# Token factors of the input norm: spread by two DMAs through DRAM, and used a unit later

**Trace summary.** One profiled execution on the slowest core, in us unless ns is written; L12 is line 12 of the kernel. 1 busy time (PEld: TensorE's weight loads), 2 busy tenths in 40 slices (PEclk: granted clock), 3 DMA queues, 4 the chain that ended last, 5 costly groups with the idle time before them and its releaser, 6 DMA issues.

```text
span 887.5 us, 12929 instructions; the slowest of 8 cores (879.9 to 887.5 us)
## 1 busy us (share of the span) xinstructions
PE 858.2 (97%) x4732; PEld 737.0 (83%) x4732; DVE 626.4 (71%) x1128; ACT 510.0 (57%) x755; POOL 279.5 (31%) x334
## 2 busy tenths in 40 slices
PE   6899999989999999999999999999999998999996
PEld 4678888868888888888887889898898988999884
DVE  4769988548876757876759858757964837666565
ACT  6575656467555767555656554556366435445474
POOL 2537871001220000320126618824961880000001
PEclk9999999999999999999999999999999999999998
DMA  8854447785446584443473653582465244585651
GB/s 261 252 179 173 145 143 237 210 267 186 143 151 223 167 265 159 172 143 119 144 225 96 208 203 100 167 284 85 142 219 174 96 143 143 168 268 174 190 185 73
DMA packets 50895, 157.14 MB, mean 177 GB/s; under 512 B 4848, under 2 KB 13456, under 8 KB 50832
## 3 DMA queue, kind: packets, MB, share of 16 engines
q1 hardware_dynamic: 48480, 148.94, 52.0%
q10 hardware_dynamic: 2352, 7.37, 2.7%
HBM read 144.72 MB, written 11.57 MB: 176 GB/s over the span
## 4 chain that ended last, share of the span: by engine, by line
PE 82%; DMA 7%; DVE 4%; ACT 3%; issue 2%; POOL 1%; SPq 1%; ACTq 0%; DVEq 0%
PE bank L1408 24%; PE bank L1410 24%; PE bank L1409 24%; DMA lo_scratch<-w_lo 4%; PE bank L1553 3%; PE bank L1614 1%; PE bank L1587 1%; DMA xin<-in_x 1%; DMA xrows<-in_x 1%; DVE m L1237 1%; DMA w_again<-in_units 1%; PE bank L1507 1%; PE bank L1508 1%; POOL w_lo L738 1%; DVE conv_out L1167 1%
## 5 line engine op out<-in xcount | busy, mean ns | idle before, releaser
L1408 PE MATMUL bank<-h_hi,w_hi 128*128 128x512 f32 (+2 forms) x920 | 337.4, 367 | 3.9 <-DVE pf L1303 2.5
L1410 PE MATMUL bank<-h_hi,w_lo 128*128 128x512 f32 (+2 forms) x920 | 330.6, 359 | 0.0
L1409 PE MATMUL bank<-h_lo,w_hi 128*128 128x512 f32 (+2 forms) x920 | 330.1, 359 | 0.0
L738 POOL TENSOR_TENSOR w_lo<-w_raw,w_hi 128x256 fp32r<-128x256 f32 x272 | 231.8, 884 | 218.5 <-ACT w_hi L784 218.1
L1408 PEld LDWEIGHTS bank<-h_hi,w_hi 128*128 128x128 f32 x920 | 175.2, 190 | 28.6 <-DVE pf L1303 3.0
L1410 PEld LDWEIGHTS bank<-h_hi,w_lo 128*128 128x128 f32 x920 | 175.1, 190 | 26.1
L1409 PEld LDWEIGHTS bank<-h_lo,w_hi 128*128 128x128 f32 x920 | 175.2, 190 | 22.8
L1167 DVE SCALAR_TENSOR_TENSOR conv_out<-cbuf,par,conv_out 128x512 f32<-128x512 f32 x160 | 128.0, 800 | 83.6 <-ACT conv_out L873 78.5
L784 ACT ACTIVATE w_hi<-w_raw 128x1024 fp32r<-128x1024 f32 x114 | 119.8, 1057 | 64.6 <-DMA w_raw<-in_units 64.2
L747 POOL TENSOR_TENSOR h_lo<-xch,h_hi 128x256 fp32r<-128x256 f32 x48 | 42.5, 904 | 236.2 <-ACT h_hi L819 236.2
L879 ACT ACTIVATE conv_out<-conv_out,par 128x512 f32<-128x512 f32 x80 | 57.7, 722 | 80.0 <-DVE conv_out L1171 79.8
(11 more groups left out here) (235 smaller groups left out, 1282.8 us busy)
## 6 DMA issues: line engine op xcount, KB each, us to landing
w_raw<-in_units SPq DMA_DIRECT2D x114, 512.0 KB, 3.8
w_again<-in_units SPq DMA_DIRECT2D x60, 512.0 KB, 3.8
w_lo<-lo_scratch SPq DMA_DIRECT2D x60, 512.0 KB, 5.0
lo_scratch<-w_lo SPq DMA_DIRECT2D x20, 512.0 KB, 5.8
xch<-in_x_channels SPq DMA_DIRECT2D x12, 512.0 KB, 10.7
xrows<-in_x ACTq DMA_DIRECT2D x12, 512.0 KB, 7.0
m<-acs_scratch SPq DMA_DIRECT2D x8, 512.0 KB, 7.6
xin<-in_x SPq DMA_DIRECT2D x4, 512.0 KB, 6.4
```

The costliest lines, as they stand in the source:

```text
L738: last = pool.tensor_tensor(w_lo[s][:, part], w_raw[s][:, part], w_hi[s][:, part].bitcast(F32), ALU.subtract)
L1408: pe.matmul(dst, lh, rh, start=start, stop=False)
L1409: pe.matmul(dst, lh, rl, start=False, stop=False)
L1410: return pe.matmul(dst, ll, rh, start=False, stop=stop)
```

**Timings so far.**

| what | value |
|---|---|
| time, median of 3 (lowest to highest) | 890.76 us (889.88 to 891.25) |
| profiled execution: its own time | not given apart from the three above |
| profiled execution: span of the slowest core (core 1) | 887.5 us |
| spans of the eight cores | 879.9 to 887.5 us |
| TensorE busy | 858.2 us (97%) |
| VectorE busy | 626.4 us (71%) |
| ScalarE busy | 510.0 us (57%) |
| GpSimd busy | 279.5 us (31%) |
| transfers of 512 KB on ScalarE's queue (`xrows`), issue to landing | 7.0 us median |
| chain that ended last | TensorE 82%, DMA 7%, VectorE 4%, ScalarE 3% |

**Task.**

```python
def rms_norm(x, g):
    xf = x.astype(jnp.float32)
    y = xf * lax.rsqrt(jnp.mean(xf * xf, axis=-1, keepdims=True) + EPS)
    return (y * g.astype(jnp.float32)).astype(x.dtype)

# x: 2048 tokens x 1024 channels
h = rms_norm(x, norm_g[i])
proj = h @ w_in[i]
z, xbc, dt_raw, u, z_pool, g_a, g_b = jnp.split(proj, split_idx, axis=-1)
xbc = jax.nn.silu(causal_depthwise_conv(xbc, conv_w[i], conv_b[i]))
dt = jax.nn.softplus(dt_raw + dt_bias[i])
...  # chunked scan over all tokens, gate, pooling branch, merge, final norm
```

**Change tried.** For blocks 1 to 3, the factors (one number for each token, four columns on 128 partitions) are no longer turned into four diagonal matrices and multiplied by a matrix of ones into PSUM. They are written to DRAM by a DMA that ScalarE issues, and read back by a second one that gives every partition all 512 of them. They arrive in the order (token, chunk), so the normalising product reads them with a stride of four elements. The two DMAs stand a unit apart; the normalising of the eight channel tiles begins at `s[7]` in place of `s[6]`, and the product for dt moves from the end of unit 14 to right behind the matmuls of unit 15.

```diff
--- before.py
+++ after.py
@@ -76,7 +76,6 @@
 STATE_BANK = (4, 5)
 Y_OFF_BANK = (4, 5)
 X_BANKS = tuple(range(KT))
-SPREAD_BANK = 6
 DT_BANK = 7
 SUM_TO_END, SUM_PARTS, SUM_OWN = 256, 384, 448
 Z_BANK = (6, 7)
@@ -124,12 +123,13 @@
         put(s[0], ("x_rows", b, 0), ("x_rows", b, 1))
         put_before(s[2], ("x_square", b, 0), ("x_rows", b, 2), ("x_square", b, 1), ("x_rows", b, 3))
         put_before(s[3], ("x_square", b, 2), ("x_square", b, 3))
-        put_before(s[4], ("x_root", b), ("x_diagonal", b))
-        put_before(s[5], ("x_spread", b))
+        put_before(s[4], ("x_root", b), ("x_factor", b))
+        put_before(s[5], ("x_rows_out", b))
+        put_before(s[6], ("x_spread", b))
         for k in range(KT):
-            put_before(s[6 + k], ("x_norm", b, k))
-            put(s[6 + k], ("x_parts", b, k))
-        put(s[14], ("dt_mm", b))
+            put_before(s[7 + k], ("x_norm", b, k))
+            put(s[7 + k], ("x_parts", b, k))
+        put_before(s[15], ("dt_mm", b))
         put(s[15], ("dt_abs", b))
         put_before(s[16], ("dt_series", b))
         put_before(s[18], ("dt_sum", b), ("dt_weight", b))
@@ -442,6 +442,7 @@
         KEPT = [s for s in UNITS if kept(s)]
         lo_dram = nc.dram_tensor("lo_scratch", (len(KEPT), P, UW), F32).ap()
         acs_dram = nc.dram_tensor("acs_scratch", (HEADS, OWN), F32).ap()
+        factor_dram = nc.dram_tensor("factor_scratch", (NB, P, NC), F32).ap()
 
         def semaphore(name):
             return ctx.enter_context(nc.semaphore(name))
@@ -467,6 +468,8 @@
                      for s in range(RING)]
         x_in = [sig(f"x_in{c}", BLOCKS, 16) for c in range(NC)]
         acs_out = semaphore("acs_out")
+        factor_out = sig("factor_out", stages("x_rows_out"), 16)
+        factor_in = sig("factor_in", stages("x_spread"), 16)
         rows_in = [sig(f"rows_in{s}", GS[s::2], 16 * OC) for s in range(2)]
         mix_in = sig("mix_in", GS, 16)
         x2_in = semaphore("x2_in")
@@ -518,7 +521,7 @@
 
         vector_link = semaphore("vector_link")
         wdt_full = semaphore("wdt_full")
-        x_diagonal = sig("x_diagonal", stages("x_diagonal"))
+        x_factor = sig("x_factor", stages("x_factor"))
         x_normed = sig("x_normed", stages("x_norm"))
         x_meansq = sig("x_meansq", stages("x_root"))
         x_scaled = sig("x_scaled", stages("x_scale"))
@@ -563,7 +566,6 @@
 
         unit_done = sig("unit_done", UNITS)
         x_psum = sig("x_psum", stages("x_tr"))
-        spread_psum = sig("spread_psum", stages("x_spread"))
         dt_psum = sig("dt_psum", BLOCKS)
         dt_tok = sig("dt_tok", BLOCKS)
         sums_psum = sig("sums_psum", BLOCKS)
@@ -803,6 +805,18 @@
                     elif b > 1:
                         act.wait_ge(squares.sem, squares.at(b - 1, c + 2))
                     act.dma_start(xrows[c % 2][:], xb[b, c]).then_inc(rows_x_in[c % 2].sem, 16)
+                elif kind == "x_rows_out":
+
+                    b, = args
+                    act.wait_ge(x_factor.sem, x_factor.at(b))
+                    act.dma_start(factor_dram[b], rqx[:]).then_inc(factor_out.sem, 16)
+                elif kind == "x_spread":
+
+                    b, = args
+                    act.wait_ge(factor_out.sem, factor_out.at(b))
+                    if b > 1:
+                        act.wait_ge(x_normed.sem, x_normed.at(b - 1, KT - 1))
+                    act.dma_start(spread[:], factor_dram[b].partition_broadcast(P)).then_inc(factor_in.sem, 16)
                 elif kind == "x_root":
                     part = slice(args[1], args[1] + 1) if args[0] == 0 else slice(0, NC)
                     act.wait_ge(x_meansq.sem, x_meansq.at(*args))
@@ -1088,20 +1102,21 @@
                     dve.scalar_tensor_tensor(h_lo[b % 2][:, k], bank[X_BANKS[k]][:], ng[:, k:k + 1],
                                              h_hi[b % 2][:, k].bitcast(F32), ALU.mult, ALU.subtract)\
                         .then_inc(first_lo.sem, 1)
-                elif kind == "x_diagonal":
+                elif kind == "x_factor":
 
                     b, = args
                     dve.wait_ge(x_root.sem, x_root.at(b))
-                    link(dve.reciprocal(rqx[:], rrx[:]))
-                    for c in range(NC):
-                        last = dve.tensor_scalar(spread[:, chunk(c)], ident[:], rqx[:, c:c + 1], None, ALU.mult)
-                    last.then_inc(x_diagonal.sem, 1)
+                    if b > 1:
+                        dve.wait_ge(factor_out.sem, factor_out.at(b - 1))
+                    dve.reciprocal(rqx[:], rrx[:]).then_inc(x_factor.sem, 1)
                 elif kind == "x_norm":
                     b, k = args
                     c = k * NC // KT
-                    dve.wait_ge(spread_psum.sem, spread_psum.at(b))
+                    dve.wait_ge(factor_in.sem, factor_in.at(b))
                     dve.wait_ge(x_in[c].sem, x_in[c].at(b))
-                    dve.scalar_tensor_tensor(xch[:, k], xch[:, k], ng[:, k:k + 1], bank[SPREAD_BANK][:],
+                    by_token = xch[:, k].rearrange("p (c t) -> p c t", c=NC)
+                    factors = spread[:].rearrange("p (t c) -> p c t", c=NC)
+                    dve.scalar_tensor_tensor(by_token, by_token, ng[:, k:k + 1], factors,
                                              ALU.mult, ALU.mult).then_inc(x_normed.sem, 1)
 
 
@@ -1490,13 +1505,6 @@
                         last = pe.transpose(bank[X_BANKS[k]][:, chunk(c)], xin[:, c, k * P:(k + 1) * P], ident[:])
                         if c == NC - 1:
                             last.then_inc(x_psum.sem, 1)
-                elif kind == "x_spread":
-                    b, = args
-                    if b > 1:
-                        pe.wait_ge(x_normed.sem, x_normed.at(b - 1, KT - 1))
-                    pe.wait_ge(x_diagonal.sem, x_diagonal.at(b))
-                    pe.matmul(bank[SPREAD_BANK][:], ones[:], spread[:], start=True, stop=True)\
-                        .then_inc(spread_psum.sem, 1)
                 elif kind == "dt_mm":
                     b, = args
                     if b == 0:
```

**Estimate beforehand.** TensorE was taken to set the pace in blocks 0 to 2, other engines' time mostly hidden. Terms: -2.6 + 1.0 + 1.5 - 1.5 = -1.6 us, about 889.2 us, range 886.0 to 892.5.

**Effect.** Slower: a run takes 0.71% more time than it did.

| kernel | ratio to the kernel before | 95% interval |
|---|---|---|
| the change | 1.0071 | 1.0051 to 1.0090 |

The kernel before took 889.88 us (median of 7 runs, 889.22 to 891.25). The ratio makes that 6.3 us more (0.0071 x 889.88), 896.2 us. The median over all seven runs of the change is 911.03 us, because in four of them two to four cores ran at a lower granted clock; the ratio is that of its other three runs, 895.34 to 896.77 us. The forecast was 889.2 us.

A forecast was written before the change was run, and what follows sets the result against it.

The forecast's parts named there:

- The matmuls that spread the factors go, 2.6 us less: Blocks 1 to 3, TensorE: three pairs of factor-spreading matmuls vanish, 0.86 us on the chain each time, so 2.6 us less.
- The latency of the two DMAs is hidden: The two new transfers, issued a unit (about 5.9 us) apart with normalising a unit later, were expected to cost no time.
- TensorE waits for the copy of the dt rows, 1.0 us: Transposes right after the dt product: TensorE waits for ACT's copy of it, 0.35 us three times, 1.0 us more.
- The slow product, 3 us on VectorE, of which 1.5 us reach TensorE: Block 1, normalising product with factors in SBUF: six of eight slow by 0.5 us, 3 us; 1.5 reach the dt product.
- The serial chain of scratch stores starts earlier and relieves the wait at 181 us, 1.5 us: The unit releasing the store-and-reload chain now precedes the dt product, easing TensorE's 2.42 us wait at 181 us: 1.5 us less.
- The strongest way to a slower end: Eight contended, strided products delay the last channel tile's split by 5 us; TensorE stands at the dt product; 893.5 us.

**Why the prediction was wrong.**

The change made the kernel slower by 0.71% (6.3 us, interval 0.51% to 0.90%), and one cause made it so. The product that normalises the activations read its 512 factors from PSUM in plain order and took 0.73 us. Since the change it reads them from SBUF with a step of four elements, and takes 1.14 us beside an idle GpSimd and 1.62 us in block 1, where GpSimd is busy. VectorE had almost no time to spare in that block, so the eighth channel tile came late and TensorE stood 4.5 us at the product with the dt weights, and then ran at half its clock, for 5.5 us on core 5. With all of the change kept and only the factors copied into PSUM ahead of the product, the kernel was 0.32% faster than before (ratio 0.9968, 0.9954 to 0.9983).

Point by point, as the forecast of 889.2 us had it:

- **The matmuls that spread the factors go, 2.6 us less.** No run undoes this alone, but two bracket it: the new schedule with matmuls and diagonals gave a ratio of 0.9988 (0.9979 to 0.9998), the new schedule with DMAs and the factors in PSUM 0.9968 (0.9954 to 0.9983). The difference is 1.8 us, with intervals that overlap. It is less than 2.6 us, and the traces show where the rest can have gone: without the first of the three pairs of matmuls TensorE reaches the next transposition early and waits 0.8 us there for ScalarE, at about 63 us, on seven of the eight cores of the change and on none of the kernel before. So the first pair had been nearly free. Consistent in size, not shown by itself.
- **The latency of the two DMAs is hidden.** Right. They took 4.1 to 9.6 us to land on core 5, and VectorE waited for them once, 0.6 us.
- **TensorE waits for the copy of the dt rows, 1.0 us.** Right in kind, smaller: three waits of 0.24 us, 0.7 us. The new schedule brought a second wait that the forecast did not have: 1.0 us for VectorE's `xdd_lo` at about 160 us, on every core of the change.
- **The slow product, 3 us on VectorE, of which 1.5 us reach TensorE.** This is the step that failed, by its size. The forecast priced the contention with GpSimd and got it nearly right (0.5 us for six of eight; measured 0.48 us at the middle). It gave the step of four no price of its own in the sum, and that was another 0.40 us for each product: with plain order in SBUF the product took 0.74 us beside an idle GpSimd. Together 8 x 0.89 = 7.1 us of VectorE, not 3. And it let half of the delay vanish, though VectorE was already busy for 24.5 of each 25 us from 75 to 125 us. On core 5, 4.5 us reached TensorE at the dt product and 1.2 us at a wait for `xdd_lo` before it (a low part that VectorE forms for the state's matmuls), and the clock, which the forecast did not count, took 2.6 us more. The sum 4.5 + 1.2 + 2.6 = 8.3 us stands where the forecast had 1.5.
- **The serial chain of scratch stores starts earlier and relieves the wait at 181 us, 1.5 us.** Right in its mechanism. With the new schedule alone, matmuls and diagonals kept, TensorE was busy for 20.00 of 20 us from 170 to 190 us on all eight cores; before, core 1 reached 17.24. That kernel had a ratio of 0.9988 although it had the short waits of the new order as well. Core 1 gained more than the wait: the clock no longer fell behind it, and 95 matmuls started in those 20 us in place of 72 (4.8 us of work). Five of the eight cores had no loss there to win back, so the size for the slowest core is not shown by itself.
- **The strongest way to a slower end.** It was named: all eight products contended and stepping, the last split 5 us late, TensorE standing at the dt product, 893.5 us. (With 5 in place of 1.5 us the forecast's own sum gives 892.7 us; where the other 0.8 us come from the forecast does not say.) The mechanism came true, and it had been given too small a chance. Its time fell 2.7 us short of 896.2 us. It had not counted the fall of the clock (1.6 to 2.6 us on cores 2 to 7) nor the two waits for `xdd_lo`; that the 2.7 us are so near to the price of the clock is luck.

The terms as measured on core 5, in us: -2.6 (matmuls) + 4.5 (wait at the dt product) + 2.6 (clock) + 0.7 (dt rows) + 2.2 (waits for `xdd_lo`, 1.2 and 1.0) + 1.2 (waits for `conv_out`, 1.5 against 0.3) = 8.6. A wait is counted from the end of the matmul ahead of it, 0.39 us after its start, where the next one would have started after 0.23 us; for eight more waits this is an estimated 8 x 0.16 = 1.3 us, together 9.9. TensorE's transpositions of the dt rows (ScalarE's copies of the dt product), from the first in block 0 to the last in block 3's preparation, give the whole on a core. The rows have the least, middle and greatest duration in ns, then the first and the last start in us. Core 5 before and after, then core 4 before and after:

```profile
L1514 PE MATMUL bank<-ident,dt_rows x16: 221/223/277, 37.4 to 403.2; 64*128 64x64 f32 x16
```

```profile
L1522 PE MATMUL bank<-ident,dt_rows x16: 221/223/272, 37.6 to 413.7; 64*128 64x64 f32 x16
```

```profile
L1514 PE MATMUL bank<-ident,dt_rows x16: 221/223/277, 36.9 to 408.0; 64*128 64x64 f32 x16
```

```profile
L1522 PE MATMUL bank<-ident,dt_rows x16: 221/223/272, 38.3 to 412.1; 64*128 64x64 f32 x16
```

Core 5 took 376.1 us in place of 365.8, 10.3 us more. Core 4, which in the kernel before had waited at 178 and 195 us, took only 2.7 us more. Over cores 2 to 7 it was 2.7 to 10.3 us more, 7.3 us in the mean. The time is that of the slowest core, which is not always the same one, and it rose by 6.3 us; how that number splits into the terms is not shown.

The step of four and the second SBUF operand both count. With the factors in SBUF in plain order, put there by a copy of ScalarE, the product took 1.22 us in block 1, TensorE waited 2.0 to 3.1 us at the dt product, its clock fell behind that wait on two of the eight cores, and the ratio was 1.0005 (0.9990 to 1.0020). So contention alone ate the whole gain, and the step made a loss of it. The Trainium skill, "SBUF — State Buffer", section "Who interferes with whom", says that a VectorE instruction with two SBUF inputs contends with a GpSimd instruction that reads SBUF, and one with at most one SBUF input outside the two-port modes does not. The trace agrees: 0.73 us from PSUM in block 1, 1.22 us from SBUF in plain order, and 0.74 us for the one product there that found GpSimd idle. The same page of the Trainium skill, in "Specifications (TRN2)", gives SBUF lines of 16 bytes, with a penalty for each access that crosses to a new one. A step of four fp32 elements does so every time, and the trace's 1.14 against 0.74 us agrees in direction.

That the wait at the dt product is the main road from the slow product to the time was shown by moving the dt chain of block 1 a unit later: the product still took 1.61 us there, the wait was gone, the clock stayed at 1.00 from 130 to 141 us, and the ratio was 0.9988 (0.9978 to 0.9999). The smaller road, the wait of 0.7 to 1.3 us for `xdd_lo` at about 115 us, was still there.

**What to carry to other kernels.**

Moving an operand from PSUM to SBUF is not free even if its engine looks hidden: look up how long the readers take beside a busy GpSimd, count how many readers there are, and give each property of the new form (second SBUF input, step) a price of its own. Where an engine is busy for 98% of a stretch, do not halve a delay without a reason (of 7.1 us, 4.5 + 1.2 reached TensorE here); follow it in full to the next instruction of the bottleneck that consumes its result, and ask whether other work can stand there instead. A wait of the bottleneck may cost more than its length, because the clock behind it can fall (4.5 us of waiting cost up to 7.1 us here). And work that is taken from the bottleneck can have filled a wait: the first of the removed pairs of matmuls, 0.86 us, left a wait of 0.8 us in its place.

**What the runs showed of the hardware.**

- Behind a wait of TensorE the granted clock can fall to 0.50, and the length of the wait alone does not say whether it does. In the change, waits of 3.9 to 4.5 us at the dt product were followed by it on all eight cores; on core 5 it lasted 5.5 us, with 0.43 us from start to start. With the factors in SBUF in plain order the same wait was 2.0 to 3.1 us: six cores stayed at 1.00, the one with 3.1 us among them, and two fell to 0.50, behind 2.28 and 2.89 us. In the kernel before, core 1 fell behind a wait of 2.42 us. Its row has the stretch and its length, the busy times of PE, PEld, DVE, ACT and POOL with counts, then the granted clock, 0.53:

```profile
183.50:187.00 3.50, 3.50 (x10) 2.78 (x9) 1.99 (x5) 2.57 (x6) 0.00 (x0) 0.53 1.04 298
```

- VectorE's product of 128x512 fp32 elements took 1.14 us with one operand in SBUF at a step of four elements, 0.74 us with all in order; beside a busy GpSimd 1.62 and 1.22 us. With that operand in PSUM it took 0.73 us in both places. ScalarE pays too: its copy of the same factors with that step took 1.12 to 1.16 us, where its copy of 128x512 elements in order (`h_hi`) took 0.62.
- Storing 128 times 16 bytes to DRAM landed in 4.1 to 5.6 us; the same 2 KB as 512 pieces of 4 bytes took 16.6 to 19.6 us.
